# SBUF offsets of weight slots and left operands, and single feed-forward halves, in a two-layer hybrid block

**Trace summary.** The page is one execution under the profiler, slowest core; times in us unless marked ns, Lnnn a source line. Parts: engine busy times, 40 slices in busy tenths (PEclk is TensorE's granted clock), DMA queues, the critical chain, the costliest instruction groups (busy, mean ns, idle before and its releaser), DMA issues.

```text
span 1079.8 us, 19038 instructions
## 1 busy us (share of the span) xinstructions
PE 1066.8 (99%) x7649; PEld 973.7 (90%) x7650; DVE 641.0 (59%) x1144; ACT 565.3 (52%) x892; POOL 685.3 (63%) x359
## 2 busy tenths in 40 slices
PE   8999999999999999999999999999999999999997
PEld 7999999998898988888899999999988979888886
DVE  6788679455655652345558877793647544324454
ACT  7645864434656544444464567644346554444443
POOL 4887769627684457754378859685278644586442
PEclk9999999999999999999999999999999999999999
DMA  8544545625553665565555545556256355556653
GB/s 296 175 157 138 184 140 166 177 81 159 194 167 130 210 193 182 192 191 182 189 175 169 168 138 175 148 166 158 76 196 195 102 181 187 185 187 194 188 184 115
DMA packets 63335, 183.33 MB, mean 170 GB/s; under 512 B 18576, under 2 KB 19088, under 8 KB 63248
## 3 DMA queue, kind: packets, MB, share of 16 engines
q1 hardware_dynamic: 47936, 172.48, 50.1%
q10 hardware_dynamic: 15312, 9.64, 3.3%
HBM read 179.47 MB, written 2.62 MB: 169 GB/s over the span
## 4 chain that ended last, share of the span: by engine, by line
PE 92%; DVE 4%; DMA 1%; ACT 1%; issue 1%; DVEq 0%; POOL 0%; SPq 0%; POOLq 0%; ACTq 0%
PE psum L537 21%; PE psum L538 21%; PE psum L539 21%; PE psum L566 12%; PE psum L567 6%; PE psum L711 1%; PE psum L751 1%; DMA sb_raw<-weights 1%; PE psum L1140 1%; PE psum L641 1%; PE psum L931 1%; PE psum L924 1%; PE psum L806 1%; PE psum L734 1%; DVE sb_region_c L1946 1%
## 5 line engine op out<-in xcount | busy, mean ns | idle before, releaser
L434 POOL TENSOR_TENSOR sb_low<-sb_raw,sb_high 128x1024 fp32r<-128x1024 f32 x257 | 626.9, 2458 | 303.5 <-ACT sb_high L424 289.5
L424 ACT ACTIVATE sb_high<-sb_raw 128x1024 fp32r<-128x1024 f32 x322 | 340.2, 1062 | 369.2 <-DMA sb_raw<-weights 337.4
L537 PE MATMUL psum<-sb_h_both,sb_high 128*128 128x256 f32 x1096 | 310.3, 283 | 0.6 <-DVE sb_ff L2365 0.5
L538 PE MATMUL psum<-sb_h_both,sb_high 128*128 128x256 f32 x1096 | 307.6, 281 | 0.0
L539 PE MATMUL psum<-sb_h_both,sb_low 128*128 128x256 f32 x1096 | 307.2, 280 | 0.0
L537 PEld LDWEIGHTS psum<-sb_h_both,sb_high 128*128 128x128 f32 x1096 | 206.6, 189 | 2.6 <-DVE sb_ff L2365 1.0
L539 PEld LDWEIGHTS psum<-sb_h_both,sb_low 128*128 128x128 f32 x1096 | 207.4, 189 | 0.0
L538 PEld LDWEIGHTS psum<-sb_h_both,sb_high 128*128 128x128 f32 x1096 | 206.9, 189 | 0.1
L566 PE MATMUL psum<-sb_h_both,sb_high 128*128 128x512 f32 x544 | 191.0, 395 | 0.0
L567 PE MATMUL psum<-sb_h_both,sb_low 128*128 128x256 f32 x544 | 152.5, 280 | 0.0
L434 DVE TENSOR_TENSOR sb_low<-sb_raw,sb_high 128x1024 fp32r<-128x1024 f32 x65 | 93.1, 1432 | 82.5 <-ACT sb_high L424 82.2
(11 more groups left out here) (326 smaller groups left out, 1762.2 us busy)
## 6 DMA issues: line engine op xcount, KB each, us to landing
sb_raw<-weights SPq DMA_DIRECT2D x322, 512.0 KB, 3.6
sb_pre_gain<-pre_gains ACTq DMA_DIRECT2D x6, 512.0 KB, 4.5
sb_post_gain<-post_gains ACTq DMA_DIRECT2D x6, 512.0 KB, 4.5
sb_kx<-mem SPq DMA_DIRECT2D x2, 512.0 KB, 4.6
sb_x<-x SPq DMA_DIRECT2D x1, 1024.0 KB, 10.7
t_dram<-sb_sq ACTq DMA_DIRECT2D x4, 256.0 KB, 2.9
out<-sb_x SPq DMA_DIRECT2D x4, 256.0 KB, 2.2
m_dram<-sb_m ACTq DMA_DIRECT2D x8, 64.0 KB, 1.9
```

Source lines behind the costliest of these rows:

```text
L424: nc.scalar.activation(high[n % HIGHS], raw[n % RAWS], ACT.Copy).then_inc(high_ready, 1)
L434: eng.tensor_tensor(low[k], raw[k], high[n % HIGHS].bitcast(F32), ALU.subtract).then_inc(low_ready[k], 1)
L537: pe.matmul(out, a[0], b[0], start=start, stop=False, **kw)
L538: pe.matmul(out, a[0], b[1], start=False, stop=False, **kw)
```

**Timings so far.**

| what | value |
|---|---|
| time, median of 3 runs | 1081.51 us (1081.42 to 1082.9) |
| the profiled execution's own time | 1081.57 us |
| its span in the profile | 1079.8 us |
| mean granted TensorE clock | 0.998 of full speed |
| TensorE matmul busy | 1066.8 us (99% of the span) |
| VectorE busy | 641.0 us (59%) |
| ScalarE busy | 565.3 us (52%) |
| GpSimd busy | 685.3 us (63%) |
| chain of waits | TensorE 92%, VectorE 4%, DMA 1%, ScalarE 1% |

**Computes.**

```python
def reference(x, mem, ...):
    for l in range(DEPTH):
        h = _rms_norm(x, norm_mix_pre[l])
        y = _hybrid_mixer(h, positions, w_in[l], ...)
        x = x + _rms_norm(y, norm_mix_post[l])
        h = _rms_norm(x, norm_x_pre[l])
        mem_n = _rms_norm(mem, norm_mem[l])
        y = _memory_cross_attention(h, mem_n, w_xq[l], w_xkv[l], w_xo[l])
        x = x + _rms_norm(y, norm_x_post[l])
        h = _rms_norm(x, norm_ffn_pre[l])
        y = _swiglu(h, w_gu[l], w_down[l])
        x = x + _rms_norm(y, norm_ffn_post[l])
    return x

def _swiglu(h, w_gu, w_down):
    gate, up = jnp.split(h @ w_gu, 2, axis=-1)
    return (jax.nn.silu(gate) * up) @ w_down
```

**Modification.** All high slots begin at byte 64 of 512, all raw and low slots at byte 192. The places that serve as high left operands (`attn`, `region_b`, `gates`) are moved behind the others, to byte 64, and those of the low ones (`decay`, `m`) to byte 192; the feed-forward activations become two tiles, one at 64 and one at 192. The parts of h and of the memory begin at byte 0. `in_pairs` returns False, so every feed-forward half is computed with three matmuls of 256 columns.

```diff
@@ -74,7 +74,8 @@
 FIRST_AT = [sum(key[0] < layer for key in ORDER) for layer in range(DEPTH + 1)]
 RAWS, HIGHS = 5, 4
 LINE = 512
-LOW_AT, HIGH_AT, H_AT = (128, 192, 256, 320, 64), (64, 192, 256, 320), 0
+LOW_AT, HIGH_AT, H_AT = (192,) * RAWS, (64,) * HIGHS, 0
+LEFT_HIGH_AT, LEFT_LOW_AT = 64, 192
 TOTAL = len(ORDER)
 HALF_AT = {key: n for n, key in enumerate(ORDER)}
 
@@ -182,23 +183,26 @@
         h_both_t = sb("h_both", 2 * D * TILES, F32R)
         h_t = sb("h_place", D * TILES, F32, h_both_t)
         y_t = sb("y", D * TILES)
-        gates_t = sb("gates", 2 * D * TILES)
         conv_t = sb("conv", 3 * D * TILES)
+        mem_low_t = sb("mem_low", D * TILES, F32R)
         th_t = sb("th", 1024)
         sq_t = sb("sq", 1024)
-        decay_t = sb("decay", 2048)
-        attn_t = sb("attn", 2048)
-        m_t = sb("m", 2048)
         ra_t = sb("region_a", 2048)
-        rb_t = sb("region_b", 2048)
         rc_t = sb("region_c", 1024)
         kd_t = sb("k_rope", KV_HEADS * S)
         v_t = sb("v", KV_HEADS * S)
+        line_up(LEFT_HIGH_AT)
+        attn_t = sb("attn", 2048)
+        rb_t = sb("region_b", 2048)
+        gates_t = sb("gates", 2 * D * TILES)
+        line_up(LEFT_LOW_AT)
+        decay_t = sb("decay", 2048)
+        m_t = sb("m", 2048)
 
         selb_t = sb("sel_bias", TILES * S, BF16, conv_t, 2 * D * TILES)
-        pre_gain_t = sb("pre_gain", D, F32, gates_t, 3 * D)
+        step = (LEFT_LOW_AT - LEFT_HIGH_AT) % LINE // 4
+        pre_gain_t = sb("pre_gain", D, F32, gates_t, 3 * D + step)
         mem_high_t = sb("mem_high", D * TILES, F32R, conv_t, 2 * D * TILES)
-        mem_low_t = sb("mem_low", D * TILES, F32R)
         tiny_t = sb("tiny", 480)
         after_t = sb("after", P, F32R)
         g_round_t = sb("g_round", 16, F32R)
@@ -206,7 +210,7 @@
         gain_t = sb("post_gain", D, F32, rc_t)
         y_high_t, y_low_t = sb("y_high", D * TILES, F32R, rb_t), sb("y_low", D * TILES, F32R, decay_t)
         ox_high_t, ox_low_t = sb("ox_high", D * TILES, F32R, attn_t), sb("ox_low", D * TILES, F32R, m_t)
-        ff_t = sb("ff", 2 * 3 * 512, F32R, gates_t)
+        ff_high_t, ff_low_t = sb("ff_high", 3 * 512, F32R, gates_t), sb("ff_low", 3 * 512, F32R, gates_t, 3 * 512 + step)
         qx_high_t, qx_low_t = sb("qx_high", D * TILES, F32R, gates_t), sb("qx_low", D * TILES, F32R, rb_t)
         kx_high_t, kx_low_t = sb("kx_high", D * TILES, F32R, y_t), sb("kx_low", D * TILES, F32R, kx_t)
         vx_high_t, vx_low_t = sb("vx_high", D * TILES, F32R, vx_t), sb("vx_low", D * TILES, F32R, conv_t)
@@ -223,7 +227,7 @@
         mem_gain = feat(mem_high_t), feat(mem_low_t)
         y_parts = feat(y_high_t), feat(y_low_t)
         ox = feat(ox_high_t), feat(ox_low_t)
-        ff = tuple(ff_t[:, n:n + 3 * 512].rearrange("p (r k t) -> p r k t", r=3, k=2) for n in (0, 3 * 512))
+        ff = tuple(t[:, :].rearrange("p (r k t) -> p r k t", r=3, k=2) for t in (ff_high_t, ff_low_t))
         vx = tuple(t[:, :].rearrange("p (c d) -> p c d", c=TILES) for t in (vx_high_t, vx_low_t))
         rope = rope_t[:, :].rearrange("p (w t) -> p w t", w=4)
         ident = const_t[:, C_IDENT:C_IDENT + P]
@@ -396,7 +400,7 @@
             return psum[:, b:b + 2, :].rearrange("p b (s t) -> p b t s", s=2)
 
         def in_pairs(i):
-            return (1 if plan.layer + 1 == DEPTH else 0) < i < FF_SLOTS - 1
+            return False
 
         def slot_of(part, i):
             return ff_sum[part] if in_pairs(i) else in_halves(bank((part, i)))
```

**After the run.** New time over old: 0.9931, so faster.

The changed kernel takes 1074.24 us (median of 4 runs, 1073.38 to 1077.14), the kernel before 1082.2 us (median of 4 runs): a ratio of 0.9931, 95% interval 0.9903 to 0.9959, so a small gain, clear of the noise. The profiled execution took 1073.77 us, with a span of 1072.0 us, where the one of before took 1081.57 us with 1079.8 us.

What follows compares the result with a forecast made beforehand. The prediction took the start-to-start pitch of TensorE's matmuls, busy 99% of the span, as the bound. Savings of 10.5, 3 and 1 us summed to 15 us, giving 1,066.5 us, range 1,058 to 1,079 us.

Steps and rivals of the forecast that it cites:

- The pitch of the unpaired halves: Dense matmuls with h and the memory's: new offsets save 0.07 us a half over 153 halves, about 10.5 us.
- The way to a slower end: Moving-weight products: equal offsets make matmuls 6% slower, costing 15 us, and half 36 fast by chance; about 1,095 us.
- Taking the pairs apart: Feed-forward: the 68 paired halves, 2.80 us each against 2.75 us for a well placed unpaired one, give another 3 us.
- The products with moving weights: 512-column matmuls, left operand loaded, about 256 us: loads move to 64 and 192; 1 us saved, 5 us either way possible.
- TensorE was busy 99% and waited for nothing: Whole span: TensorE's matmuls follow without a wait, so the distance between their starts sets the end.
- the uncertainty that the forecast named: Products with weights moving and left operand loaded: nothing tells whether new offsets help; 5 us either way taken as possible.

**Where the prediction was right and where it failed.**

The forecast was a gain of 15 us, to 1,066.5 us; measured were 1074.24 us, a gain of 8.

- *The pitch of the unpaired halves (the distance from one matmul's start to the next), 10.5 us to be gained.* Right, and rather too low: the unpaired halves and the memory keys gave about 12.5 us, the full saving in matmuls with loaded weights (15.9 + 0.9) less that of the paired halves (4.3). One half of the kernel before that happened to have the new offsets took 2.75 us where its neighbour took 2.84. With the change the halves take 2.72 us (113.3 ns a matmul, where most ran at 118), apart from first ones behind other work. The way to a slower end that was named, a half that was fast by chance, did not come: the pattern by slots was real, and the 512-column products did not get slower.
- *Taking the pairs apart, 3 us.* Right, and somewhat too low: the 68 halves that had been paired fell from 190.3 to 186.0 us. What was not seen is that this hangs on the offsets. The parting alone, with the old offsets, took 1081.96 us (before: 1080.82). The new offsets with the pairs kept took 1078.4, since a paired half then takes 2.83 us and a single one 2.72.
- *The products with moving weights, 1 us.* Right in size: 256.3 to 255.3 us.
- *TensorE was busy 99% and waited for nothing, so that a shorter pitch goes to the end in full.* This step failed. It was read from the kernel before, where VectorE's chain of operations in the mixers, from the first top-k step to the gated attention output, had just finished in time; the 99% do not show how little slack was left. That chain took 134 us in each layer and stayed as it was or grew (layer 1: 133.7 to 136.9 us), so TensorE ran into it, and its waits rose from 3.9 to 12.7 us. The forecast had no term for that. The measured time lies within the stated range of 1,058 to 1,079 us, but the uncertainty that the forecast named was that of the products with moving weights, and these came out as forecast.

The main cause of the measured outcome is thus two-sided: the offsets, together with the parting of the pairs, shorten the steps of TensorE by about 17.7 us, and waits, most of them for VectorE in the mixers, give 8.8 of it back, with 1.1 lost elsewhere. Both sides were shown: with 12 us a layer of VectorE's convolution work left out, the changed kernel took 1066.54 us, and the kernel before stayed at 1081.23 us (1080.82 with all of the work). That the former is just the time forecast is chance: the steps gave more than was forecast, and 5.1 us of waits were left.

What is not settled: why the steps are longer at some offsets of the loaded operand (only the effect was measured); how much of VectorE's chain is time in which GpSimd's low parts block it; and why the DMA that gathers the elimination's matrix landed 1.2 to 1.3 us later after the change (5.3 and 5.0 us against 4.0 and 3.7). The change alone doesn't explain that: with VectorE's work cut it landed in 3.7 and 3.9 us in the changed kernel, and in 4.4 and 5.1 in the kernel before.

**What to carry to other kernels.**

An engine that is busy 99% can hide a second engine that is nearly as critical: before summing a saving on the first, take the longest chain of the others between two fixed points and compare it with the time that the first will need; the smaller saving counts. The length of such a chain in the profile isn't yet its least length, since it contains idle time too (VectorE was idle for 24.2 of the 134.4 us here). What tells is a run with some of the second engine's work left out: here it changed nothing before the change (1081.23 us against 1080.82) and gave 7.7 us after it (1074.24 to 1066.54). A repeating slot pattern with different offsets is an experiment already made: the half that has the offsets to come tells the price of the change. And two parts of a change need not add up: the parting of the pairs was worth nothing alone (1081.96 us against 1080.82), the offsets alone 2.4 us (1078.4), not clear of the noise, and both together 8, so measure them apart and together.

**What the runs showed of the hardware.**

- The start-to-start distance of 256-column fp32r matmuls depends on where the loaded weights begin (byte offsets within 512, the kernel's own unit), with the moving operand at 0: 118 ns a matmul for most placings of before, 113.3 ns for 64 (high) and 192 (low) in the changed kernel. In the kernel before, the median of a half of 24 such matmuls went from 2.74 us (320 and 192) to 2.95 (256 and 256) over the 20 placings; 64 and 192 took 2.76 there, so this pair is not the only fast one; why it takes 2.72 in the changed kernel isn't shown. The granted clock was 0.998, the level of 2.4 GHz, in both. The Trainium skill, page "TensorE: Matmul & The Clock Gate", section "Back-to-back issue gap", gives N / 2.4 + 2.5 ns for a warm, isolated matmul, from which 109 ns is an estimate for 256 columns; the trace lies above it at either offset, by 4 and by 9 ns.
- The best offsets for one shape are not those for another: a paired half (512 and 256 columns) took 2.80 to 2.83 us with its weights at 64 and 192, and 2.74 us with 64 and 256, where an unpaired half took 2.76 and 2.82, all in the kernel before.
- A VectorE operation of 0.23 us took 2.35 us when it started 0.14 us behind a GpSimd operation of 2.40 us, and a VectorE product of two SBUF operands of 0.68 us took up to 2.84 us and then ended 0.55 us behind GpSimd's. The profile shows both as busy time of VectorE.
